# Encoder layer on eight cores: roots spread on chip, warm-up matmuls and a new order of VectorE's work in the first pass

**Profile.** How to read it: one execution, slowest core, us unless ns; L and a number is a source line. 1 busy time by engine, 2 the same in 40 slices (tenths; PEclk the granted TensorE clock), 3 DMA queues, 4 the chain that set the end, 5 groups by cost and what they waited for, 6 DMA issues and landing times.

```text
span 3378.2 us, 51557 instructions; the slowest of 8 cores (3374.5 to 3378.2 us)
## 1 busy us (share of the span) xinstructions
PE 3317.6 (98%) x16950; PEld 1569.6 (46%) x16950; DVE 2480.2 (73%) x4040; ACT 1018.7 (30%) x1664; POOL 263.9 (8%) x378
## 2 busy tenths in 40 slices
PE   6999999999999999999999999999999999999999
PEld 3545444444444444444444444444444444444444
DVE  6666787777867767787777877767787777877742
ACT  3331332414333241332314233241332314233131
POOL 1000101001010100101000010100101000010200
PEclk9999999999999999999999999999999999999999
DMA  8999998677675767758577675767758576664655
GB/s 191 216 211 185 232 244 193 206 159 232 157 210 198 169 222 162 237 158 197 205 159 236 152 211 196 167 217 165 241 152 208 201 151 233 157 205 150 161 170 119
DMA packets 124482, 644.72 MB, mean 191 GB/s; under 512 B 14400, under 2 KB 15680, under 8 KB 76352
## 3 DMA queue, kind: packets, MB, share of 16 engines
q1 hardware_dynamic: 80592, 484.66, 43.6%
q0 software_dynamic: 43056, 155.73, 26.8%
q10 hardware_dynamic: 576, 1.05, 0.1%
HBM read 706.10 MB, written 59.01 MB: 226 GB/s over the span
## 4 chain that ended last, share of the span: by engine, by line
PE 91%; DVE 3%; issue 3%; DMA 2%; ACT 1%; DVEq 0%; POOL 0%; SPq 0%; ACTq 0%; POOLq 0%
PE ps L563 57%; PE ps L872 18%; PE ps L828 6%; PE ps L806 3%; PE ps L811 3%; PE ps L589 1%; PE ps L707 1%; DMA ring<-wscr 1%; ACT hT L940 1%; PE ps L667 1%; DMA ring<-wts 0%; DVE st L1194 0%; DVE ps L1192 0%; PE ps L631 0%; DMA rsb<-rsd 0%
## 5 line engine op out<-in xcount | busy, mean ns | idle before, releaser
L563 PE MATMUL ps<-hT,ring 128*128 128x512 bf16 (+1 forms) x9608 | 2002.4, 370 | 10.8 <-DVE hT L1237 5.0
L563 PEld LDWEIGHTS ps<-hT,ring 128*128 128x128 bf16 x9608 | 914.2, 98 | 1067.7 <-issue 18.4
L1139 DVE SCALAR_TENSOR_TENSOR acc<-gl,vcol,acc 128x512 f32<-128x512 bf16 x1769 | 1212.4, 745 | 0.0
L872 PE MATMUL ps<-ring,RR 128*128 128x512 bf16 x2772 | 600.9, 379 | 0.0
L1086 ACT ACTIVATE sgt<-ps 128x512 bf16<-128x512 f32 (+1 forms) x374 | 214.5, 578 | 828.0 <-PE ps L563 799.6
L872 PEld LDWEIGHTS ps<-ring,RR 128*128 128x128 bf16 x2772 | 271.1, 98 | 327.0 <-issue 0.4
L1438 DVE TENSOR_TENSOR RR<-ps,sgt 128x512 bf16<-128x512 f32 (+1 forms) x374 | 248.3, 665 | 193.1 <-PE ps L563 147.6
L883 ACT ACTIVATE RR<-ps,vcol 128x512 bf16<-128x512 f32 (+1 forms) x340 | 223.0, 671 | 242.3 <-PE ps L563 240.6
L1510 POOL DMA_DIRECT2D ring<-wts x126 | 92.4, 734 | 2292.6 <-PE ps L563 1999.7
L935 ACT ACTIVATE junk<-xa 128x1024 bf16<-128x1024 f32 x61 | 64.3, 1053 | 551.6 <-DVE xa L1464 551.6
L828 PE MATMUL ps<-ring,hT 128*128 128x512 bf16 x1040 | 227.2, 379 | 0.5 <-DVE hT L1408 0.5
(11 more groups left out here) (137 smaller groups left out, 1875.7 us busy)
## 6 DMA issues: line engine op xcount, KB each, us to landing
ring<-wscr SPq DMA_DIRECT2D x336, 1024.0 KB, 6.0
ring<-wts POOLq DMA_DIRECT2D x94, 1024.0 KB, 12.5
xa<-xp SPq DMA_DIRECT2D x64, 512.0 KB, 10.4
xT<-xt SPq DMA_DIRECT2D x15, 2048.0 KB, 15.5
yp<-xa POOLq DMA_DIRECT2D x60, 512.0 KB, 6.3
xst<-xp SPq DMA_DIRECT2D x58, 512.0 KB, 9.1
ring<-wts POOLq DMA_DIRECT2D x32, 768.0 KB, 10.0
wscr<-ring SPq DMA_DIRECT2D x23, 1024.0 KB, 11.1
```

The source lines that it names most:

```text
L563: ins = pe.matmul(psf(b, width(m)), lhsT=W[:, kc, w0:w0 + 128], rhs=h[:, kc, cols(m)], start=(kc == 0), stop=(kc == 7))
L872: ins = pe.matmul(psf(b), lhsT=RR[:, j, tcol(m, i)], rhs=W[:, kk, :], start=(j == 0), stop=(j == NJ - 1))
L1139: dve.scalar_tensor_tensor(out=dst, in0=src, scalar=w, in1=a, op0=ALU.mult, op1=ALU.add).then_inc(sig, 1)
```

**Timings so far.**

- time, three runs: 3388.98, 3698.08 (median), 3875.37 us
- profiled execution: time / span of the slowest core: 3379.74 us / 3378.2 us
- granted TensorE clock, all cores: 0.995 to 0.997
- TensorE busy: 3317.6 us, 98%
- VectorE busy: 2480.2 us, 73%
- mean DMA rate: 191 GB/s
- first gate matmul of group 0: 25.15 us after the span's start
- load of the spread roots of group 1 (rsb<-rsd, in the chain): from 83.50 us, 13.65 us long
- diagonals(2) on VectorE (xa<-ident_b,vcol): from 50.37 us, 4.29 us long

**Reference program.**

```python
def layer(x, conv_hist, ...):
    h = rmsnorm(x, g_mix)
    z = h @ w_in + b_in                        # 1024 -> 4096: a_lin, a_gate, u, v (512 each), g_a, g_b
    ...
    glu = a_lin * jax.nn.sigmoid(a_gate)
    xc = jnp.concatenate([conv_hist.astype(glu.dtype), glu], axis=1)
    new_conv = xc[:, -(CONV_K - 1):]
    yc = depthwise_causal(xc, w_dw, b_dw)      # 31 taps
    y_a = jax.nn.silu(layernorm(yc, ln_a_g, ln_a_b)) @ w_a_out + b_a_out

    vn = layernorm(v, ln_v_g, ln_v_b)
    y_b = (u * spatial_gating(vn, w_s, b_s)) @ w_b_out

    x = x + (g_a * y_a + g_b * y_b) @ w_o

    h2 = rmsnorm(x, g_ffn)
    gu = h2 @ w_ffn_in                         # 1024 -> 2 x 2816
    x = x + (jax.nn.silu(gu[..., :D_FF]) * gu[..., D_FF:]) @ w_ffn_out
    return x, new_conv, vn
```

**Modification.**

- The first group's squares of prompt and sample are done apart. Four products with one column each put the prompt's sums on the partitions; root and reciprocal act on 128x4; VectorE multiplies the identity with them (128x512), and a product with ones spreads the result into PSUM, from which h is made.
- 56 and 24 matmuls of 128 columns on the bf16 identity are issued into bank 7 around the first narrow product; nothing reads them.
- Group 1's roots are spread the same way, between the second and third convolution product (bank "rs1"), and copied to rsb; the way through memory is kept for later groups.
- The statistics of each v tile are done ahead of the root of the tile before it, and diagonals(2) behind all of v.
- In the first pass the sample's transpose (hT2) and its fg/fu groups come behind the prompt's first fg/fu groups.
- The first cast load waits for the sample's x instead of the second quarter of x. SyncE writes the v weights back ahead of the load of group 1's x, and loads the residual rows of the first pass (xa) at the turn of "gb1" instead of "b_out".

```diff
@@ -308,7 +312,6 @@
                     seq.append(("hT2", *T2[j]))
-                seq += [("hT2", *x) for x in T2[4:]]
             else:
...
@@ -327,12 +330,12 @@
 
-        order = [("rs0", m, 0) for m in ITERS[0]]
+        order = [("rs0", 0, 0), ("rsm", 0, 0), ("rs0", S, 0)]
         order += [("gate", m, i) for m in ITERS[0] for i in range(4)]
...
         order += [("u", m, i) for i in range(4) for m in ITERS[0]]
-        order += [("cv", 0, cc) for cc in DG] + [("cv", S, 0)]
+        order += [("cv", 0, 1), ("cv", 0, 2), ("rs1", 1, 0), ("cv", 0, 3), ("cv", S, 0)]
         order += [("gate", 1, i) for i in range(4)]
...
@@ -709,12 +716,29 @@
 
+            def warm(n):
+                for _ in range(n):
+                    pe.matmul(psf(7, 128), lhsT=ident_b[:], rhs=ident_b[:], start=True, stop=True)
+
             pe.wait_ge(c_mem, 6)
+            pe.wait_ge(c_idb, 1)
+            pe.wait_ge(s_add0, 2)
+            warm(56)
             pe.wait_ge(s_add0, 7)
-            for m in ITERS[0]:
-                b = take_bank("rs0", m, 0)
-                pe.matmul(psf(b, width(m)), lhsT=ones_f[:], rhs=sum0[:, cols(m)], start=True,
-                          stop=True).then_inc(pe_["rs0"], 1)
+            b = take_bank("rs0", 0, 0)
+            for i in range(4):
+                ins = pe.matmul(ps[:, b, i:i + 1], lhsT=sum0[:, i * 128:(i + 1) * 128],
+                                rhs=ones_f[:, 0:1], start=True, stop=True, skip_group_check=True)
+            ins.then_inc(pe_["rs0"], 1)
+            warm(24)
+            pe.wait_ge(s_rsm0, 1)
+            b = take_bank("rsm", 0, 0)
+            pe.matmul(psf(b), lhsT=ones_f[:], rhs=rsb[:, 0:512], start=True,
+                      stop=True).then_inc(pe_["rsm"], 1)
+            pe.wait_ge(s_adds, 7)
+            b = take_bank("rs0", S, 0)
+            pe.matmul(psf(b, 128), lhsT=ones_f[:], rhs=sum0[:, cols(S)], start=True,
+                      stop=True).then_inc(pe_["rs0"], 1)
             W = weights(-1, "a_gate")
...
@@ -739,6 +763,11 @@
                 ins.then_inc(pe_["cv"], 1)
+                if cc == 2:
+                    pe.wait_ge(s_rsm1, 1)
+                    b = take_bank("rs1", 1, 0)
+                    pe.matmul(psf(b), lhsT=ones_f[:], rhs=rsb[:, 0:512], start=True,
+                              stop=True).then_inc(pe_["rs1"], 1)
             pe.wait_ge(ev_["lin"], cnt("lin", S, 3))
...
@@ -845,6 +874,8 @@
                     for m in M:
+                        if s == 0 and m == S:
+                            to_hT(S, 0)
                         for jj in range(2):
...
@@ -983,26 +1014,34 @@
             act.wait_ge(c_mem, 6)
+            def sample_squares(ks):
+                for k in ks:
+                    if k >= 2:
+                        act.wait_ge(s_adds, max(1, k - 2))
+                    act.activation(out=sq0[:, k % 2, 512:640], in_=xts_sb[:, k, :],
+                                   func=AF.Square).then_inc(s_sqs, 1)
+
             act.activation(out=se[:, 0, 4:5], in_=epst[:], func=AF.Sqrt)
...
                 act.wait_ge(d_x0[k // 2], 16)
-                if k == 0:
-                    act.wait_ge(d_xts, 16)
                 if k >= 2:
...
                                func=AF.Square).then_inc(s_sq0, 1)
-                act.activation(out=sq0[:, k % 2, 512:640], in_=xts_sb[:, k, :],
-                               func=AF.Square).then_inc(s_sq0, 1)
+            act.wait_ge(d_xts, 16)
+            sample_squares(range(2))
+            act.wait_ge(pe_["rs0"], cnt("rs0", 0, 0))
+            act.activation(out=se[:, 1, 0:4], in_=psf(bank("rs0", 0, 0), 4), func=AF.Sqrt,
+                           scale=1.0, bias=epsd[:]).then_inc(ev_["rs0"], 1)
+            sample_squares(range(2, 8))
+            act.wait_ge(pe_["rs0"], cnt("rs0", S, 0))
+            act.activation(out=rsb[:, 512:640], in_=psf(bank("rs0", S, 0), 128),
+                           func=AF.Sqrt, scale=1.0, bias=epsd[:]).then_inc(ev_["rs0"], 1)
             act.dma_start(out=bvin[:], in_=b_v.partition_broadcast(128)).then_inc(d_bvin, 16)
...
                 128)).then_inc(d_row, 16)
-            for m in ITERS[0]:
-                act.wait_ge(pe_["rs0"], cnt("rs0", m, 0))
-                act.activation(out=rsb[:, cols(m)], in_=psf(bank("rs0", m, 0), width(m)),
-                               func=AF.Sqrt, scale=1.0, bias=epsd[:]).then_inc(ev_["rs0"], 1)
             act.wait_ge(d_vec, 16)
...
@@ -1014,6 +1053,10 @@
                                bias=col("b_dw", cc)).then_inc(ev_["cv"], 1)
+                if cc == 2:
+                    act.wait_ge(pe_["rs1"], 1)
+                    act.activation(out=rsb[:, 0:512], in_=psf(bank("rs1", 1, 0)),
+                                   func=AF.Copy).then_inc(ev_["rs1"], 1)
             act.wait_ge(pe_["cv"], 4)
...
@@ -1232,7 +1277,10 @@
                 dve.wait_ge(d_xT, 16 * m)
-                dve.wait_ge(d_rsb, 16 * m)
+                if m == 1:
+                    dve.wait_ge(ev_["rs1"], 1)
+                else:
+                    dve.wait_ge(d_rsb, 16 * (m - 1))
                 for k in range(8):
...
@@ -1279,22 +1327,34 @@
             for k in range(1, 8):
-                dve.wait_ge(s_sq0, 2 * (k + 1))
+                dve.wait_ge(s_sq0, k + 1)
                 if k > 1:
                     dve.wait_ge(s_add0, k - 1)
-                dve.tensor_tensor(out=sum0[:], in0=sum0[:] if k > 1 else sq0[:, 0, :],
-                                  in1=sq0[:, k % 2, :], op=ALU.add).then_inc(s_add0, 1)
+                dve.tensor_tensor(out=sum0[:, 0:512], in0=sum0[:, 0:512] if k > 1 else sq0[:, 0, 0:512],
+                                  in1=sq0[:, k % 2, 0:512], op=ALU.add).then_inc(s_add0, 1)
             dve.wait_ge(ev_["rs0"], 1)
-            dve.reciprocal(out=rsb[:, 0:512], in_=rsb[:, 0:512]).then_inc(s_rsb0, 1)
-            dve.wait_ge(s_rsb0, 1)
+            dve.reciprocal(out=rs_[:, 1, 0:4], in_=se[:, 1, 0:4]).then_inc(s_rcp0, 1)
+            dve.wait_ge(s_rcp0, 1)
+            dve.tensor_tensor(out=rsb[:, 0:512].rearrange("p (i q) -> p i q", q=128),
+                              in0=ident_f[:].unsqueeze(1).broadcast_to([128, 4, 128]),
+                              in1=rs_[:, 1, 0:4].unsqueeze(2).broadcast_to([128, 4, 128]),
+                              op=ALU.mult).then_inc(s_rsm0, 1)
+            for k in range(1, 8):
+                dve.wait_ge(s_sqs, k + 1)
+                if k > 1:
+                    dve.wait_ge(s_adds, k - 1)
+                dve.tensor_tensor(out=sum0[:, 512:640],
+                                  in0=sum0[:, 512:640] if k > 1 else sq0[:, 0, 512:640],
+                                  in1=sq0[:, k % 2, 512:640], op=ALU.add).then_inc(s_adds, 1)
+            dve.wait_ge(pe_["rsm"], 1)
             dve.wait_ge(c_g, 1)
...
                 dve.scalar_tensor_tensor(out=hT[0][:, k, 0:512], in0=xT[:, k, :],
-                                         scalar=col("g_mix", k), in1=rsb[:, 0:512],
+                                         scalar=col("g_mix", k), in1=psf(bank("rsm", 0, 0)),
                                          op0=ALU.mult, op1=ALU.mult).then_inc(s_h, 1)
...
             dve.reciprocal(out=rsb[:, 512:640], in_=rsb[:, 512:640]).then_inc(s_rsb0, 1)
-            dve.wait_ge(s_rsb0, 2)
+            dve.wait_ge(s_rsb0, 1)
             for k in range(8):
...
@@ -1309,13 +1369,21 @@
             dve.wait_ge(d_bvin, 16)
-            for j, (m, i) in enumerate(tiles(0)):
-                v_stats(m, i)
-                v_root(m, i)
-                if j == 0:
-                    diagonals(2)
+            V = tiles(0)
+            v_stats(*V[0])
+            for j in range(1, len(V)):
+                v_stats(*V[j])
+                v_root(*V[j - 1])
+            v_root(*V[-1])
+            diagonals(2)
             sample_v()
             diagonals(3)
+            conv_to(0, 6)
+            dve.wait_ge(s_rs1, 1)
+            dve.tensor_tensor(out=rsb[:, 0:512].rearrange("p (q i) -> p q i", i=4),
+                              in0=ident_f[:].unsqueeze(2).broadcast_to([128, 128, 4]),
+                              in1=rs_[:, 0, 0:4].unsqueeze(1).broadcast_to([128, 128, 4]),
+                              op=ALU.mult).then_inc(s_rsm1, 1)
             conv_to(0, 20)
...
@@ -1495,7 +1563,7 @@
                 d_rso, 16)
-            eng.wait_ge(d_rso, 16 * m)
+            eng.wait_ge(d_rso, 16 * (m - 1))
             eng.wait_ge(s_h, h_value(m - 1, 7))
...
@@ -1550,7 +1620,7 @@
                                channel_multiplier=1).then_inc(c_idf, 1)
-            pool.wait_ge(d_x0[1], 16)
+            pool.wait_ge(d_xts, 16)
             cast_in(0)
...
@@ -1630,12 +1700,11 @@
             load_first_rows(sp)
+            write_back(LOAD_NO[-1, "v"])
             load_xT(sp, 1)
...
             sp.dma_start(out=wsq[:], in_=w_sq).then_inc(d_wsg, 16)
-            write_back(LOAD_NO[-1, "v"])
             write_back(LOAD_NO[-1, "u"])
-            spread_roots(sp, 1)
```

(24 more changed lines are left out.)

**After the run.** Change in run time: -0.36%.

| | before | after |
|---|---|---|
| undisturbed executions, median | 3387.4 us (5) | 3374.5 us (8) |
| ratio after / before, 95% interval | | 0.9964 [0.9955, 0.9973] |
| profiled execution: time / span | 3379.74 / 3378.2 us | 3372.01 / 3370.5 us |
| granted clock of the cores | 0.995 to 0.997 | 0.996 to 0.999 |

In some executions of either kernel the cores of one die ran at a lower clock, so the medians over all of them (3491.0 and 3376.1 us) don't compare; the ratio leaves those executions out.

The account below looks back on a forecast made before the run. TensorE, busy 98% of the span, was taken as the bound. Gains of 2.5 + 2 + 3 + 8 - 1.5 + 3 = 17 us, less 4 for DMA, left 13 us off 3380 to 3389: about 3372 us, range 3355 to 3392.

Parts of the forecast that it names:

- the second group's roots: Ahead of the second group's gate products: spreading the roots on chip wins 8 us, less 1.5 us for the added product.
- v's evictions: The projections wait 5.0 us for the evictions of v; later diagonals should mostly remove this, 3 us won.
- The start: Up to v: 4.5 us won, 2.5 us ahead of the first gate product and 2 us in the first 32.
- the narrow root and reciprocal: Between the last add and the first gate product: a four-column reciprocal wins 2.5 us, despite an identity product and more hand-overs.
- warmed-up gate products: First 32 gate products take 9.00 us, the same shape later 7.07 us; the warm-up may give back 2 us.
- Moving the sample's transpose: In the first pass the sample's transpose waits 3.2 us for VectorE; moving it wins 3 us.
- the DMA term: At DMA shares of 1.01 and 0.99, weights can't all come earlier and x's load follows a 1 MB write: 4 us off.

**Why the total came close and most of its terms did not.**

**The main cause.** The time falls by 0.36% (interval 0.27 to 0.45) because TensorE has fewer and shorter pauses in the first pass, and the part without which nothing is gained is that the second group's roots no longer go through memory. With this one part put back the kernel took 1.0004 [0.9989, 1.0018] of the time before: the whole gain was gone. In the kernel before, TensorE had finished the convolution at about 93 us and waited until 98 for h, which waited for a load that took 13.65 us, behind a store of 2 KB that took 6.29 us (core 0). With the rest of the change in place the roots are ready 8 us sooner, but the store then took 16.52 us and the load 13.49 (core 4), and the second group's gate products began at 99.95 us (mean of the cores) in place of 97.17 before and 87.67 after. Spread on chip, the roots are done before the convolution is: TensorE has no pause there, h doesn't come one chunk at a time beside an idle TensorE, and the clock isn't lowered behind a pause of 5 us (0.90 from 100 to 120 us before, 1.00 after). Forecast: 8 us less 1.5 for the added product, 6.5. Measured, by where TensorE stands before and after: 2.9 us up to the gate products and 4.5 us in the stretch behind them, 7.4 us. This term was close. What the sum missed is that other terms depended on it: with the way through memory put back, about 13 us were lost and not 7.4, as what was won ahead of it was lost too. The spread was not run on the kernel before without the other parts.

Why the store took longer is in part open. While it ran, the core's DMA engines moved 13 to 23 GB/s before and 128 to 172 with the rest of the change, by core (their busy shares were 0.5 to 1.0 and 0.8 to 1.05). That is traffic beside it, and no run took the traffic away; which of the loads and write-backs in flight held the store was not tried either. The Trainium skill (DMA: Bandwidth & Descriptors, section "Queues, rings and completion order") says that a DMA engine goes round-robin, packet by packet, between the queues that have work. That a small store takes longer beside more traffic would fit this; no trace here shows the order of the packets. The Trainium skill (DMA: Bandwidth & Descriptors, section "Anatomy of one DMA — SWDGE (gpsimd) path") puts the fixed cost of a DMA that GpSimd issues at about 2 us; the stores here, which SyncE issues, took 3.1 to 6.3 us before and 6.8 to 22.4 with the rest of the change, and the measurement decides.

**v's evictions: forecast 3 us, measured 5.7.** The prediction said that TensorE's products wait for ScalarE's evictions of v, and that later diagonals (4.29 us of VectorE's time between the first tile of v and the second) should remove most of it. With VectorE's whole order of before put back, diagonals and roots, the convolution began 5.5 us later, so the path is right. The diagonals are not all of it: each later tile's statistics came 2.65 us after the last one's before and 2.08 after. The size was off for two reasons. The waits of that stretch summed to 3.5 us (the fourth wait in the 5.0 us that the forecast started from stands in the FFN), and the clock was lowered behind them:

```profile
60.00:80.00 20.00, 17.19 (x83) 7.60 (x83) 17.25 (x30) 12.00 (x23) 3.94 (x5) 0.91 0.66 209
```

The prediction priced the pauses and not the slow products that follow one. The gain reaches the FFN output only because of the roots' spread: with the roots by memory it vanished; with them on chip, putting the order back moved the FFN output by 5.7 us and the ratio from 0.9964 to 0.9979, which is 5 us, though the two intervals overlap.

**The start: forecast 4.5 us, measured 0.9.** This is the step that failed most. The prediction counted 2.5 us for the narrow root and reciprocal and 2 us for warmed-up gate products, and took the path to the first gate product to be the prompt's chain alone. Two other things stand in the way. The 56 warm-up matmuls are in front of the narrow product on TensorE: they ended at 18.3 us where the last add was done at 16.7 (core 1). And the engines work in order: the sample's seven adds stand ahead of h on VectorE and ended at 24.3 us, though the spread roots that h is made from were ready at 21.94, and on TensorE the sample's own product, which waits for these adds, stands ahead of the gate products. With six of the adds left out the gate products began 2.7 us earlier and v 3.6 us earlier. That is as much as the forecast lacked (3.6 us).

The warm-up failed by the same pause. Its matmuls ended at 20.6 us, TensorE stood still from 21.94 to 24.46, the granted clock fell to 0.50 from about 24.5 to 28 us, and the first seven or so gate products ran at 1.2 GHz: 8.43 us for 32 (8.65 as the mean of the cores), against 9.00 on the slowest core before (mean 9.15) and 7.07 where the pause was 0.85 us. Without any warm-up the gate products began 1.0 us earlier and took 9.14 us, and the first FFN product came 0.6 us earlier; the FFN itself then took 0.6 us longer, and its output began at the same 296.44 us. What the warm-ups do is make the two small products faster, 1.00 and 1.10 us in place of 1.84 and 2.04; and they hold the first of them back by 1.4 us, the 1.6 us behind the last add less the 0.14 without them. The Trainium skill (TensorE: Matmul & The Clock Gate, "What's actually happening") says that the clock is set by how busy TensorE has been lately; the trace agrees that matmuls whose result nobody reads count, since the 24 later ones took 63 ns each where the first 56 took 99 ns.

**Moving the sample's transpose: forecast 3 us won, measured 1.9 lost.** This is the second step that failed, and here even the sign. The prediction took TensorE's wait of 3.2 us ahead of the sample's transpose to be the sample's own, and to be for VectorE. The profile names ScalarE's eviction of v as what TensorE waited for, and this is not the sample's own wait. ScalarE's list has an eviction of v ahead of the copies that the FFN needs, and this eviction waits for VectorE. Whatever comes next on TensorE waits as long: the wait is 3.8 us now, ahead of the prompt's products. The transposes, which were hidden in that stage's pauses, now stand open, with a second pause for the copy of the sample's tile. On the two cores where the clock stayed at 1.00 this pause was 2.43 us, and the FFN took 98.7 us up to the output, 1.4 more than the 97.3 with the order put back, where 1.51 us of pause stand in its place. On the six cores where the clock had fallen the pause was shorter and the products slower, together 99.1 to 100.2 us. With the order put back the same fall cost next to nothing on five of its six cores (0.8 us on one), since a wait of 1.5 us for an eviction follows, and slower products only shorten it (to 0.33 us).

**DMA: 4 us taken off, none measured.** Weights were no wait of TensorE in the first pass, before or after, in spite of a DMA share of about 1. What can come late are small loads on VectorE's path: with the start made 3.6 us faster by leaving out six of the sample's adds, VectorE waited up to 12 us for a load of 64 KB, and on the mean of the cores all of that gain was lost by the row sums.

Added up, the forecast was 4.5 + 3 + 6.5 + 3 - 4 = 13 us. Measured, at the FFN output: 0.9 + 5.7 + 7.4 - 1.9, and 0.9 us in small pieces between, which makes 13.0. The latter were not traced to a part of the change; the new order of SyncE's loads and write-backs and the new condition of the first cast load were not put back alone. That the total came within 1 us is luck: the start and the sample's move fell short by 8.5 us, and v's evictions, the roots, the small pieces and the DMA term that was not needed made up the same 8.5.

**What to carry to other kernels.**

Where engines work in order, what ends a wait is the whole list ahead of the awaited instruction, on every engine of the chain: read in the list what stands before it, warm-up matmuls and a neighbour's sums too, ahead of pricing the instruction that was made cheaper. Before moving work out of a pause, ask whether whatever comes next would wait for the same thing; if so, the pause moves with it and work that was hidden in it is exposed. And a small DMA on the critical path among large ones can take several times as long at another moment (here a 2 KB store took 3 to 6 us in one kernel and 7 to 22 in another), so gains ahead of it can vanish there: take it off the path first, then the gains ahead of it count.

**What was unexpected of the hardware.**

- A store of 2 KB took 3.1 to 6.3 us by core in one kernel, beside 13 to 23 GB/s of other traffic, and 6.8 to 22.4 in another, beside 128 to 172 GB/s. A load of 64 KB needed 42.6 us to land.
- After a pause of 3.8 us the clock fell on six cores and not on the other two. Cores 1 and 5 of the same execution, in the same window:

```profile
196.00:200.00 4.00, 3.06 (x14) 1.72 (x15) 3.48 (x9) 2.85 (x5) 0.00 (x0) 0.50 1.01 132
```

```profile
196.00:200.00 4.00, 4.00 (x27) 2.24 (x27) 3.25 (x10) 1.88 (x5) 0.00 (x0) 1.00 1.01 133
```

- The same fall of the clock cost up to 1.5 us where products follow on products, and on five of six cores nothing where a wait follows.
- Without warm-ups the 32 gate products took 9.14 us on a core whose clock column reads 1.00 throughout, against 7.07 us for the same 32 where the pause ahead of them was 0.85 us. The lengths of the products show the slow start there, and the column doesn't.
